# Moving two quarters of an input projection from one attention stage to the next

## The chip, the cores and the metric

The kernel runs on one core of a Trainium2 chip. Its time is the device time in microseconds (us). The kernel before took 1106.88 us, the median of three runs (1105.16 to 1109.57). The engines are named as the profile names them: PE multiplies matrices, PEld loads its weights, DVE does vector work, ACT does activations and copies, POOL gathers and does small vector work, and SP issues most of the DMA.

## The reference

One decoder layer is applied to a prompt of 512 tokens and to eight sequences that decode eight tokens each.

```python
z = h @ w_in                                   # one projection, 1024 -> 2048
u, q, k, v = jnp.split(z, [512, 1024, 1536], axis=-1)
y_pool = _pool_mix(u_ext, pos0, w_pool, pool_scale)   # windows 2/4/8/16, a 128x128 map per group
y_attn = attend(q, k, v)                       # prompt: causal blocks; sample: paged cache, 4096 rows
mix = jnp.concatenate([y_pool, y_attn], axis=-1) @ w_out
x = x + gt1 * mix
x = x + gt2 * _hier_moe(h2, ...)               # 32 experts, two for each token
```

For a decoding sequence the attention reads 4096 keys from a paged cache, picks three blocks of 256 keys, and takes softmax weights over these and the new keys. Everything is float32.

## The kernel before, in words

Each engine runs an instruction list of its own, written out by hand; semaphores join them. After the start (modulation, norm, the first projections) come eight batches b = 0 to 7, one for each decoding sequence (`pe_batch`, `act_batch`, `dve_batch`). A batch has two stages.

Scores: the sequence's keys come in eight chunks of 1 MB, c = 0 to 7, points ("q", 0) to ("q", 7). For each chunk PE makes eight matmuls (L1301), DVE adds the position bias and reduces a maximum (L889, L892), and ACT sums the scores of each block (L625). PE may go to chunk c only when ACT has summed chunk c-2, since two PSUM banks alternate. After chunk 7 DVE picks the blocks in a chain of small operations that ends in `ebias` (L901 to L914).

Values: ACT takes the exponentials of a chunk (L643), PE transposes them (L1329), ACT copies the transpose back (L633), and PE multiplies it with the chunk of values (L1309). The transposes of chunk g+1 stand ahead of the products of chunk g; after these comes the point ("v", g). The new keys' part (L1335) and the turn of the result (L1341) end the batch.

Keys and values share eight ring slots of 1 MB. A slot's next load is issued by SP (keys L315, values L331) when PE has used what stands in it (`kv_used`), so the values of chunk c are asked for once its scores are made, and the next batch's keys once its values are multiplied.

Between the points stands other work, called by `extra` after the chunk's own. In batches 0 to 3 this is the prompt: one 512-column quarter of `w_in` in each (u, q, k, v in this order), in four pieces m = 0 to 3 of 16 matmul records each (L1395, in batch 3 L1398). The table `z_at` says at which point PE makes a piece, `z_out_at` at which point ACT copies it out of its bank (L702). Two banks alternate; PE waits for the copy of piece m-2 before piece m. Batch 3 also has the last quarter of the modulation (L1234 and L1351), head norms (L1280; DVE L857 and L858), and the pooling map of four groups g (L1380 and L1381), scaled and copied by ACT (L693 and L694). The pooling weights are read over a part of the normed prompt hP, so that their DMA (L705) is issued by ACT behind the copy of the last piece, and the first pooling matmul waits for it.

In batches 4 to 7 the prompt's own attention and output projection stand between the points (L1412, L1429, L1444, L1454, L1463). Ahead of batch 4 ACT issues seven DMAs (L711 to L717). After batch 7 come the routing and 64 or fewer blocks of experts. Their weights, three times 2 MB for an expert, stream through the ring: SP asks for a matrix when PE has used the one two experts back (L347).

Of the kernel before, what the change touches and what calls it, by code (L numbers as in the profile page):

```python
# [47 lines left out]
def build_kernel(nc, d, o):  # L48
# [4 lines left out]
    with ctx:  # L53
# [508 lines left out]


        z_at = [{("q", 3): (0,), ("q", 5): (1,), ("q", 6): (2,), ("q", 7): (3,)}] * 2
        z_at += [{("q", 1): (0,), ("q", 3): (1,), ("q", 5): (2,), ("q", 7): (3,)}] * 2
        z_out_at = {("q", 4): (0,), ("q", 6): (1,), ("q", 7): (2,), ("s", 0): (3,)}
        points = [("q", c) for c in range(NCH)] + [("v", c) for c in range(NCH)]
        at_point = {p_: x for x, p_ in enumerate(points)}
        after = dict(zip(points[:-1], points[1:]))
# [14 lines left out]
        def _(act):  # L584
# [10 lines left out]
            def head_square(i):  # L595
                x = pieces[i][0]
                act.activation(hsq[i][:, 0:x.shape[1]], x, ACT.Square).then_inc(s["hsq"], 1)

            def head_root(i):
                w = pieces[i][0].shape[1]  # L600
                act.wait_ge(s["hsum"], i + 1)
                act.activation(hrt[i][:, 0:w], hbank[i][:, 0:w], ACT.Sqrt, scale=1.0 / HD, bias=C["eps"])\
                    .then_inc(s["hroot"], 1)
# [64 lines left out]
            for b in range(4):  # L668
                def tiles_out(kind, c):
                    if (b, kind, c) in late_at:  # L670
                        j = late_at[b, kind, c]
                        act.wait_ge(s["ada_part"], 5 + j)
                        for h in range(2):
                            act.activation(late_parts[h], B[7][:, 256 * h:256 * h + 256], ACT.Copy).then_inc(s["ada_copied"], 1)
                    for i in root_at.get((b, kind, c), ()):
                        head_root(i)
                    if (b, kind, c) in square_at:
                        if b == 1:

                            act.wait_ge(s["pooled"], 4)  # L680
                            act.wait_ge(s["stored"], 3 * 16)
                            act.wait_ge(s["zP_out"], 8)
                        if (b, kind, c) == (2, "v", 2):

                            act.wait_ge(s["ada_part"], 4 + 7)
                            act.wait_ge(s["zP_out"], 12)
                        for i in square_at[b, kind, c]:
                            head_square(i)
                    if b == 3 and kind == "v" and 3 <= c < 7:

                        g = c - 3
                        act.wait_ge(s["ypool"], g + 1)
                        act.activation(mP[:, g, :], B[5 + g % 2][:, :], ACT.Copy, scale=pscale[:, g:g + 1])  # L693
                        act.activation(mS[:, g, :], B[7 - 4 * (g % 2)][:, 0:NS], ACT.Copy, scale=pscale[:, g:g + 1])\  # L694
                            .then_inc(s["ypool_out"], 1)
                    for m in z_out_at.get((kind, c), ()):
                        act.wait_ge(s["zP"], 4 * b + m + 1)
                        if b == 3 and m == 0:

                            act.wait_ge(s["normed"], 6)  # L700
                        dst = (uX[:, m, HIST:HIST + NP], qP[:, m, :], kP[:, m, :], vP[:, m, :])[b]
                        act.activation(dst, zbank[m][:, :], ACT.Copy).then_inc(s["zP_out"], 1)  # L702
                        if b == 3 and m == 3:

                            act.dma_start(wpool, d["w_pool"].rearrange("g p n -> p g n")).then_inc(s["wpool_in"], 16)  # L705
                act_batch(b, tiles_out)
            act.wait_ge(s["zP_out"], 16)

# [506 lines left out]
        def _(pe):  # L1215
# [15 lines left out]
            def ada_part(bank, w):  # L1231
                for k in range(KT):
                    j = k % 4
                    last = pe.matmul(bank[32 * j:32 * j + 32, :], scT[:, NSEQ * k:NSEQ * k + 32], w[:, k, :], start=k < 4, stop=k >= 4)  # L1234
                last.then_inc(s["ada_part"], 1)
# [32 lines left out]
            def head_sum(i):  # L1268
                w = pieces[i][0].shape[1]
                pe.wait_ge(s["hsq"], i + 1)  # L1270
                if i == 1:

                    pe.wait_ge(s["hroot"], 1)
                if i in (5, 8, 9):

                    pe.wait_ge(s["hroot"], 8 if i > 5 else 4)
                if i in (4, 7):

                    pe.wait_ge(s["ada_done"], 2 + 4 + (6 if i == 4 else 7))
                pe.matmul(hbank[i][:, 0:w], C["heads"], hsq[i][:, 0:w], start=True, stop=True).then_inc(s["hsum"], 1)  # L1280
# [63 lines left out]
            for b in range(4):  # L1344
                def tiles(kind, c):

                    if (b, kind, c) in cols_at:
                        j = cols_at[b, kind, c]
                        pe.wait_ge(s["ada_copied"], 4 + 2 * j + 2)
                        for i in range(4):  # L1350
                            last = pe.matmul(B[7][:, NSEQ * i:NSEQ * (i + 1)], late_parts[i // 2][:, 128 * (i % 2):128 * (i % 2) + 128],  # L1351
                                             C["sel"], start=True, stop=True)
                        last.then_inc(s["ada_cols"], 1)
                    if (b, kind, c) in late_at:
                        j = late_at[b, kind, c]
                        pe.wait_ge(slot_full[late_slot[j]], 16 * late_nth[j])
                        pe.wait_ge(s["ada_done"], 6 + j)
                        if j == 6:

                            pe.wait_ge(s["hroot"], 6)  # L1360
                        if j == 7:

                            pe.wait_ge(s["hroot"], 10)
                        ada_part(B[7], slot[late_slot[j]])
                    if (b, kind, c) in sum_at:
                        pe.wait_ge(s["zP_out"], 4 * b + 4 * (kind == "v"))

                        pe.wait_ge(s["new_out"], b + 1)
                        for i in sum_at[b, kind, c]:
                            head_sum(i)  # L1370
                    if b == 3 and kind == "v" and 2 <= c < 6:

                        g = c - 2
                        if g == 0:
                            pe.wait_ge(s["pooled"], 4)
                            pe.wait_ge(s["zP_out"], 16)
                            pe.wait_ge(s["wpool_in"], 16)
                        if g >= 2:
                            pe.wait_ge(s["ypool_out"], g - 1)
                        pe.matmul(B[5 + g % 2][:, :], wpool[:, g, :], uX[:, g, HIST:HIST + NP], start=True, stop=True)  # L1380
                        pe.matmul(B[7 - 4 * (g % 2)][:, 0:NS], wpool[:, g, :], uxs[:, g, :, HIST:US], start=True, stop=True)\  # L1381
                            .then_inc(s["ypool"], 1)
                    for m in z_at[b].get((kind, c), ()):
                        if m == 0 and b:
                            pe.wait_ge(s["w2_full"], 16 * b)
                            pe.wait_ge(s["zP_out"], 4 * b)
                        if m == 1 and b >= 2:

                            pe.wait_ge(s["hroot"], 4 * b - 4)
                        if m >= 2:  # L1390
                            pe.wait_ge(s["zP_out"], 4 * b + m - 1)
                        zw = w2 if b else slot[4]
                        for k in range(KT):
                            if b < 3:
                                last = pe.matmul(zbank[m][:, :], zw[:, k, 128 * m:128 * m + 128], hP[:, k, :],  # L1395
                                                 start=k == 0, stop=k == KT - 1)
                            else:
                                last = pe.matmul(zbank[m][:, :], hP[:, k, 128 * m:128 * m + 128], w2[:, k, :],  # L1398
                                                 start=k == 0, stop=k == KT - 1)
                        last.then_inc(s["zP"], 1)  # L1400
                pe_batch(b, tiles)
            pe.wait_ge(s["ypool_out"], 4)

# [304 lines left out]
```

## Time and profile before

| what | value |
| --- | --- |
| median of three runs | 1106.88 us |
| the profiled execution's own time | 1105.24 us |
| its span | 1103.3 us |
| PE busy | 895.2 us, 81% |
| DVE, ACT, POOL busy | 30%, 29%, 11% |
| DMA, mean | 374 GB/s |
| granted PE clock, mean | 0.956 |

The rest of the profiled time, 1.94 us, lies outside the span. A share of busy time is a mean over stages that differ: up to some 600 us the kernel works through the batches and the routing, and after that through the experts. Times in the rows are us from the span's start, where they are not marked ns.

### The profile page before, as it was taken

The numbers are of one execution on the slowest core, as the hardware profiler recorded it, in microseconds if no ns is written. First come the engines' busy times: TensorE is split into PE (matmuls) and PEld (weight loads), VectorE is DVE, ScalarE is ACT, GpSimd is POOL, SyncE is SP. The second block draws the span as 40 slices with busy tenths as digits, with TensorE's granted clock in tenths as the row PEclk, the third lists the DMA queues.
The fourth block names the chain that finished last, engine by engine and source line by source line (L and its number), as shares of the span: only waits on it lengthen the run. The fifth ranks groups of instructions, "written<-read, shape, count | busy, mean of one in ns | idle before, by whom it ended". The sixth has DMA issues, their size and how long they took to land. (4 is left out here: it accounts for less than half of the span.)

```text
span 1103.3 us, 19436 instructions
## 1 busy us (share of the span) xinstructions
PE 895.2 (81%) x7120; PEld 457.0 (41%) x7120; DVE 325.6 (30%) x732; ACT 318.6 (29%) x983; POOL 118.0 (11%) x184
## 2 busy tenths in 40 slices
PE   5679999998977888889857997777787777777774
PEld 2224535353434435343534554344344434443443
DVE  0442232263666584525472100000000000000008
ACT  3222615362546456343631111111111011111111
POOL 0000112000000000000322211111111111111110
PEclk9889999998989999989986999999999999999996
DMA  9999999999699986799895999999999999999976
GB/s 371 417 404 391 354 395 401 394 370 383 208 391 393 345 302 221 248 389 339 329 405 210 427 425 425 426 426 428 424 428 428 425 427 426 428 425 426 425 301 193
DMA packets 110149, 413.08 MB, mean 374 GB/s; under 512 B 16539, under 2 KB 21276, under 8 KB 94850
## 3 DMA queue, kind: packets, MB, share of 16 engines
q1 hardware_dynamic: 101026, 391.15, 89.8%
q10 hardware_dynamic: 3712, 11.82, 2.8%
q0 software_dynamic: 5344, 9.26, 2.2%
q8 instruction: 38, 0.62, 0.2%
q14 instruction: 29, 0.24, 0.1%
HBM read 400.02 MB, written 20.20 MB: 381 GB/s over the span
## 5 line engine op out<-in xcount | busy, mean ns | idle before, releaser
L1563 PE MATMUL bank<-ring,big 128*64 128x256 f32 x2048 | 235.7, 384 | 72.7 <-DMA ring<-in_w_up 42.3
L1563 PEld LDWEIGHTS bank<-ring,big 128*64 128x64 f32 x2048 | 149.0, 138 | 171.6 <-DMA ring<-in_w_up 54.1
L1584 PE MATMUL bank<-ring,big 128*64 128x512 f32 x512 | 116.9, 598 | 15.2 <-ACT big L806 15.2
L804 ACT ACTIVATE big<-bank 128x256 f32<-128x256 f32 x32 | 12.3, 385 | 387.4 <-PE bank L1563 387.4
L1156 DVE TENSOR_TENSOR big<-big,bank 128x256 f32<-128x256 f32 x32 | 13.5, 421 | 297.8 <-ACT big L804 297.8
L625 ACT ACTIVATE big<-bank 128x256 f32<-128x256 f32 x128 | 47.9, 380 | 149.2 <-DVE big L889 142.1
L1301 PE MATMUL bank<-ring,part 128*32 128x512 f32 x512 | 71.2, 643 | 10.5 <-ACT big L625 10.5
L889 DVE TENSOR_TENSOR big<-bank,cst 128x512 f32<-128x512 f32 x64 | 44.0, 688 | 99.1 <-PE bank L1301 98.7
L1309 PE MATMUL bank<-ring,big 128*16 128x128 f32 x2048 | 71.2, 282 | 0.3
L643 ACT ACTIVATE big<-big,ebias 128x256 f32<-128x256 f32 x128 | 63.4, 499 | 15.9 <-DVE ebias L914 15.9
L1160 DVE COPY big<-bank 128x512 f32<-128x512 f32 x32 | 22.1, 692 | 150.9 <-PE bank L1584 150.9
L1584 PEld LDWEIGHTS bank<-ring,big 128*64 128x64 f32 x512 | 34.2, 136 | 77.3 <-issue 54.6
L455 POOL DMA_INDIRECT big<-h2d,topi x35 | 36.9, 1053 | 263.1 <-PE bank L1550 260.6
L1329 PE MATMUL bank<-cst,big 128*128 128x128 f32 x256 | 42.7, 295 | 21.1 <-ACT big L643 20.9
L1309 PEld LDWEIGHTS bank<-ring,big 128*16 128x16 f32 x2048 | 51.8, 99 | 13.2 <-issue 11.3
L1395 PE MATMUL bank<-hP,wbuf 128*128 128x512 f32 x128 | 57.0, 598 | 0.0
L1329 PEld LDWEIGHTS bank<-cst,big 128*128 128x128 f32 x256 | 29.9, 149 | 40.4 <-ACT big L643 29.6
L491 POOL DMA_INDIRECT y<-big,topi x31 | 31.8, 1025 | 138.8 <-DVE big L1160 138.8
L892 DVE TENSOR_REDUCE bmax<-big 128x2 f32<-128x512 f32 x64 | 43.9, 686 | 2.2
L441 POOL TENSOR_SCALAR hP<-hP,modT 128x512 f32<-128x512 f32 x8 | 12.4, 1565 | 229.3 <-DVE hP L1007 229.3
L1395 PEld LDWEIGHTS bank<-hP,wbuf 128*128 128x128 f32 x128 | 23.7, 190 | 31.8 <-issue 30.1
L633 ACT ACTIVATE big<-bank 128x256 f32<-128x256 f32 x64 | 24.1, 376 | 29.9 <-PE bank L1329 29.7
(304 smaller groups left out, 994.5 us busy)
## 6 DMA issues: line engine op xcount, KB each, us to landing
ring<-in_kT SPq DMA_DIRECT2D x256, 256.0 KB, 7.5
ring<-in_v SPq DMA_DIRECT2D x256, 256.0 KB, 7.6
ring<-in_w_gate SPq DMA_DIRECT2D x32, 2048.0 KB, 27.4
ring<-in_w_up SPq DMA_DIRECT2D x32, 2048.0 KB, 27.6
ring<-in_w_down SPq DMA_DIRECT2D x32, 2048.0 KB, 27.3
ring<-in_w_ada SPq DMA_DIRECT2D x12, 2048.0 KB, 14.0
ring<-in_w_in SPq DMA_DIRECT2D x4, 2048.0 KB, 25.7
wbuf<-in_w_in SPq DMA_DIRECT2D x3, 2048.0 KB, 9.9
```

The source lines that it names most:

```text
L455: pool.indirect_dma_start(Xg[p], None, h2d, bass.IndirectOffsetOnAxis(gix[p][:, :], 0), bounds_check=2 * NT - 1, oob_is_err=False).then_in ...
L491: pool.indirect_dma_start(y2, bass.IndirectOffsetOnAxis(six[p][:, :], 0), Yo[p], None, bounds_check=4 * NT - 1, oob_is_err=False)\
L625: ins = act.activation(unused[2 * (c % 4) + n], B[c % 2][:, BLK * n:BLK * (n + 1)], ACT.Copy, accum_out=gsum[:, 2 * c + n:2 * c + n + 1])
L643: act.activation(L[:, BLK * n:BLK * (n + 1)], L[:, BLK * n:BLK * (n + 1)], ACT.Exp, bias=ebias[:, n:n + 1], accum_out=esum[:, n:n + 1]).th ...
L889: dve.tensor_tensor(L[:, CH * c:CH * (c + 1)].rearrange("p (n k) -> p n k", n=2), sc, jb, ALU.add)\
L892: ins = dve.tensor_reduce(bmax[:, 2 * c:2 * c + 2], L[:, CH * c:CH * (c + 1)].rearrange("p (n k) -> p n k", n=2), AX.X, ALU.max)
L1301: last = pe.matmul(B[c % 2][32 * j:32 * j + 32, :], qst[:, j, :], kslot[c][:, :, j, :], start=True, stop=True)
L1309: last = pe.matmul(B[4][32 * j:32 * j + 16, 0:128], PT[:, t, 16 * j:16 * j + 16], rhs, start=t == 0, stop=t == 32)
L1329: last = pe.transpose(B[g % 2][:, 128 * t:128 * t + 128], L[:, a:a + 128], C["ident"])
L1395: last = pe.matmul(zbank[m][:, :], zw[:, k, 128 * m:128 * m + 128], hP[:, k, :], start=k == 0, stop=k == KT - 1)
L1563: last = pe.matmul(B[1 + w][64 * f:64 * f + 64, 0:256], xv[:, c, h, :], wv[:, k, 256 * f:256 * f + 256], start=k == 0, stop=k == KT - 1)
L1584: last = pe.matmul(B[4 + p][64 * h:64 * h + 64, :], av[:, c, f, :], wv[:, k, 512 * h:512 * h + 512], start=k == 0, stop=k == FF // 128 - 1)
```

## The change

The tables for z get an entry for each batch. Batches 0 to 2 keep theirs. In batch 3 piece 0 stays at ("q", 1), piece 1 goes from ("q", 3) to ("q", 6), piece 2 from ("q", 5) to ("v", 0), and piece 3 from ("q", 7) to ("v", 1). The copies go to ("q", 4), ("q", 7), ("v", 1) and ("v", 2). The four pooling maps go one point later on PE, from ("v", 2) to ("v", 5) to ("v", 3) to ("v", 6), and so do their copies on ACT. No instruction is added or taken away.

```diff
-        z_at += [{("q", 1): (0,), ("q", 3): (1,), ("q", 5): (2,), ("q", 7): (3,)}] * 2
-        z_out_at = {("q", 4): (0,), ("q", 6): (1,), ("q", 7): (2,), ("s", 0): (3,)}
+        z_at += [{("q", 1): (0,), ("q", 3): (1,), ("q", 5): (2,), ("q", 7): (3,)},
+                 {("q", 1): (0,), ("q", 6): (1,), ("v", 0): (2,), ("v", 1): (3,)}]
+        z_out_at = [{("q", 4): (0,), ("q", 6): (1,), ("q", 7): (2,), ("s", 0): (3,)}] * 3
+        z_out_at += [{("q", 4): (0,), ("q", 7): (1,), ("v", 1): (2,), ("v", 2): (3,)}]
...
-                    if b == 3 and kind == "v" and 3 <= c < 7:
-                        g = c - 3
+                    if b == 3 and kind == "v" and 4 <= c < 8:
+                        g = c - 4
                         act.wait_ge(s["ypool"], g + 1)
...
-                    for m in z_out_at.get((kind, c), ()):
+                    for m in z_out_at[b].get((kind, c), ()):
...
-                    if b == 3 and kind == "v" and 2 <= c < 6:
-                        g = c - 2
+                    if b == 3 and kind == "v" and 3 <= c < 7:
+                        g = c - 3
                         if g == 0:
                             pe.wait_ge(s["pooled"], 4)
                             pe.wait_ge(s["zP_out"], 16)
```

## Rows read from the trace of the kernel before

**Rows 1.** The page's head.
```profile
span 1103.3 us, 19436 instructions
```

**Rows 2.** The chain that ended last: start us, us, what.
```profile
591.85 9.34 PE bank L1563 x64
...
656.31 6.93 PE bank L1563 x64
663.26 26.15 DMA ring<-in_w_up
```

**Rows 3.** Waits of SP's queue from 585 to 600 us: total, times, longest.
```profile
SPq L347 <- PE bank L1563: 42.5, 1, 42.5
```

**Rows 4.** Waits of PE from 260 to 560 us, the two largest.
```profile
PE bank L1329 <- ACT big L643: 20.3, 11, 5.7
PE bank L1301 <- ACT big L625: 8.9, 5, 6.1
```

**Rows 5.** PE's timeline in batch 3: start, us, what, idle before and its releaser.
```profile
266.48 1.92 PE L1301 MATMUL bank<-ring,part 128*32 128x512 f32 x16
268.33 7.13 PE L1398 MATMUL bank<-wbuf,hP 128*128 128x512 f32 x16
275.40 1.06 PE L1301 MATMUL bank<-ring,part 128*32 128x512 f32 x8
276.28 1.90 PE L1234 MATMUL bank<-ring,tblS 128*32 128x512 f32 x16
278.00 1.04 PE L1301 MATMUL bank<-ring,part 128*32 128x512 f32 x8
279.45 7.13 PE L1398 MATMUL bank<-wbuf,hP 128*128 128x512 f32 x16 [0.41 <-ACT vP L702]
286.51 1.07 PE L1301 MATMUL bank<-ring,part 128*32 128x512 f32 x8
...
288.50 1.07 PE L1301 MATMUL bank<-ring,part 128*32 128x512 f32 x8
289.75 7.13 PE L1398 MATMUL bank<-wbuf,hP 128*128 128x512 f32 x16 [0.19 <-ACT vP L702]
296.72 1.04 PE L1329 MATMUL bank<-cst,big 128*128 128x128 f32 x8
...
299.26 0.66 PE L1329 MATMUL bank<-cst,big 128*128 128x128 f32 x4 [0.35 <-ACT big L643]
...
302.42 1.13 PE L1380 MATMUL bank<-uxr,hP 128*128 128x512 f32 x2
```

**Rows 6.** ACT's timeline in batch 3.
```profile
268.34 0.38 ACT L625 ACTIVATE big<-bank 128x256 f32<-128x256 f32 x1 [6.06 <-DVE big L889]
...
294.13 0.51 ACT L643 ACTIVATE big<-big,ebias 128x256 f32<-128x256 f32 x1 [1.14 <-DVE ebias L914]
```

**Rows 7.** PE's timeline in batch 6, where its scores end.
```profile
467.05 1.07 PE L1301 MATMUL bank<-ring,part 128*32 128x512 f32 x8 [0.45 <-ACT big L625]
473.82 2.10 PE L1329 MATMUL bank<-cst,big 128*128 128x128 f32 x8 [5.71 <-ACT big L643]
475.85 1.52 PE L1309 MATMUL bank<-ring,big 128*16 128x128 f32 x32
```

**Rows 8.** Windows: stretch, length, PE, PEld, DVE, ACT and POOL busy, PEclk, DMA share, GB/s.
```profile
252.20:258.40 6.20, 6.18 (x21) 1.78 (x21) 1.82 (x4) 1.22 (x6) 0.00 (x0) 0.50 1.06 386
275.00:290.00 15.00, 14.40 (x75) 5.43 (x74) 4.61 (x8) 4.16 (x16) 0.00 (x0) 1.00 0.56 195
...
473.80:477.00 3.20, 3.17 (x36) 2.38 (x40) 0.00 (x0) 2.98 (x13) 0.00 (x0) 0.52 1.05 394
```

**Rows 9.** The DMA view's issues by line: KB each, median us to landing.
```profile
hP<-in_w_pool ACTq DMA_DIRECT2D x1, 256.0 KB, 2.7
...
out_kT<-kS ACTq DMA_DIRECT2D x1, 128.0 KB, 7.5
```

**Rows 10.** ACT's queue ahead of batch 4.
```profile
318.80 4.16 ACTq L717 DMA_DIRECT2D out_v<-vP  x1
```

## The prediction

> **What bounds the kernel now.** I read the page's head first [rows 1], then the chain of waits from its end backwards [rows 2]. From 663.26 us on it is the stream of expert weights, a DMA wait of some 26 to 28 us for each pair of experts, with PE's work between. Before 663 it is PE: each expert's products follow those of the last, back to the first expert at 591.85, and before that the routing. So the end is a DMA stream, and the question is what starts it. SP's waits say it: its queue sat 42.5 us until PE had made the first expert's gate products [rows 3], with the ring full. The stream's second part starts when PE gets there, and whatever moves PE's arrival at the first expert moves the end one for one.
>
> Then PE's arrival itself. Between 260 and 560 us the waits of PE are for ACT and DVE alone [rows 4]; no wait on a key or value load is among them. So in batches 3 to 7 the loads are in time, and PE, with the softmax and copy chains that it waits for, sets the pace. That is against a first look at the DMA: from 275 to 290 us its share falls to 0.56 [rows 8], since the slots come free late, behind the pieces of the projection. This hole costs nothing as long as nobody waits for what would have been loaded in it.
>
> **The change part by part.** No instruction is added; pieces of 7.1 us (7.06 or 7.07 from start to start, as 268.33 to 275.40) move. What counts is what they cover.
>
> Scores. In the kernel before, the last scores of batch 3 end at 288.50 + 1.07 = 289.57, and piece 3 then fills PE until 296.9; the transposes start at 296.72 with no wait [rows 5]. After the change nothing stands there. What is then bare is the softmax chain: first exponential at 294.13, released by `ebias` [rows 6], 4.56 us after the scores' end, and two exponentials before PE may transpose. Batch 6 has the same point with no other work: scores end at 467.05 + 1.07 = 468.12, transposes at 473.82, a gap of 5.70 [rows 7]. I take 5.7.
>
> Before that point: piece 1 no longer stands between chunks 3 and 4. Chunk 4 needs the sums of chunk 2, which end with ACT's pair from 268.34 [rows 6], about 269.2 by the 0.38 of one activation and the read of its sum, while the scores of 2 and 3 end at 268.4 [rows 5]: a wait of 0.8. The rest of the stretch from chunk 4 to the scores' end is 289.57 - 275.40 = 14.17 in the kernel before, of which piece 2 and its wait are 286.51 - 279.04 = 7.47. It leaves 6.70, and piece 1 adds 7.07 at ("q", 6): scores end at 269.2 + 6.70 + 7.07 = 283.0. The keys are there by then: the waits show none for them before, where each chunk was used at most 10 us later, and the last key loads of this batch were issued by 258 us. That wait is not shown at the new times; I take 0 and hold it in the upper end of the range.
>
> Values. Transposes start at 283.0 + 5.7 = 288.7, that is 8.0 before the old 296.72. Pieces 2 and 3 now come behind them, 2 x 7.07 = 14.1. Net 6.1. While PE makes piece 2, ACT gets ahead with its exponentials, so the wait of 0.35 at 299.26 [rows 5] goes: 5.75, say 5.7. The 0.41 and 0.19 ahead of the pieces are in the sum already. Elsewhere in this stage PE has next to no idle time that could take the pieces in.
>
> PE's clock. A wait of 4.21 ended at 252.2, and PE was at 0.50, the 1.2 GHz level, until 258.4 [rows 8]. After the wait of 5.71 in batch 6 it was there for 3.2 us (0.52), the eight transposes taking 2.10 instead of the 1.04 at full clock [rows 5, 7]. Half of a slow stretch is lost: 6.2/2 = 3.1 and 3.2/2 = 1.6. The new wait lies at the size of these two, so I take the middle, 2.3; the bounds are 0 (it stays at 2.4 GHz) and 3.1.
>
> The Trainium skill (TensorE: Matmul & The Clock Gate, section "The HAM clock gate (the "warmup" mystery)") gives an idle PE the half rate, and says that for modelling this ramp is under 1% of a typical kernel's span. By that last sentence the term would be left out and the sum would be 6.0. The rows have it at 1.6 to 3.1 us, small against 1103 but over a quarter of what this change does, so it stays in.
>
> Pooling weights. Their DMA is issued by ACT behind piece 3's copy. With t the end of piece 3: transposes of chunk 3, ACT's copy of them, DMA issued about t + 0.75. PE has chunk 2's products, chunk 4's transposes, and chunk 3's products to make, 2 x (0.6 + 1.0), and is at the first pooling matmul at t + 3.2. The load landed 2.7 after its issue [rows 9], at t + 3.45: a wait of 0.3. In the kernel before, the matmul at 302.42 was far enough behind. The other short load of ACT's queue took 7.5 [rows 9]; then the wait would be 5.0. I take 0.3, since the ring's loads pause again while PE is in piece 3, as they did at the old place.
>
> Copies. ACT's scaled copies go one point later. The last (about 0.9 us) now stands ahead of the batch's last scaling of the result, which waits for PE's last products (some 1.4 us) anyway: 0, and at most 0.9. DVE's head norms follow `ebias` and have no wait on PE: 0.
>
> Next batch. ACT sat 4.16 us on its seventh DMA issue ahead of batch 4 [rows 10], and PE's third chunk waits for ACT's first sums, the 6.1 in [rows 4]. Key loads of batch 4 now come in another rhythm (two early, six behind piece 3), so this queue may be less crowded: 0 to 3.9 less. The last of them still come free just before batch 4, so I take 0.
>
> Sum: 5.7 + 2.3 + 0.3 = 8.3 us slower. The profiled execution took 1105.24 (span 1103.3 and 1.94 around it), which gives 1113.5; it lay 1.64 under the median, so on the median the forecast is 1106.88 + 8.3 = 1115.2.
>
> **Rivals.**
>
> Faster: the value loads are what counts. The last value slots of batch 3 come free at 283.0 instead of 289.6, and the hole of the DMA from 275 to 290 is partly filled. If the stream of loads were the bound up to the experts, 6.6 us would come back: 1100.3. It decides from the point where PE waits on a landing between 290 and 560; the kernel before has no such wait [rows 4]. Moreover the slots of batch 3's values 1 to 7 now come free later against PE's start. Chance 0.05.
>
> Hidden: PE is later by 6 to 8 us at the end of batch 3, but a stretch behind takes it in, such as the queue of DMAs ahead of batch 4 (3.9 at most) together with the clock standing better there. 8.3 - 3.9 = 4.4: 1111.3; or all of it, 1106.9. For it: PE really idles 6.1 there for ACT. Against it: that time runs from ACT's issues, which are themselves behind batch 3's end. Chance 0.15.
>
> More than the sum: the pooling weights land late (5.0 instead of 0.3), or a key chunk does: 8.3 + 4.7 = 13.0, 1119.9. For it: 256 KB on a queue beside 1 MB chunks. Chance 0.10.
>
> The forecast itself, bare softmax plus slow clock, has 0.70. Its own range is 5.7 to 5.7 + 3.1 + 1.2 = 10.0: 1112.6 to 1116.9.
>
> **How the numbers follow.** The range takes in the partly hidden case and most of the heavy one: 1109.5 to 1119.5. Outside lie the faster case, the fully hidden one, and the tail of the heavy one, some 0.17. Half a per cent is 5.5 us, about what a measurement can tell from no change: 1112.4 and above is slower. The forecast gives 0.66 of its 0.70 to slower, the heavy case 0.10, the hidden one 0.02; same takes 0.04 and 0.13. Slower 0.78, same 0.17, faster 0.05.
>
> **What would show it.** In the changed profile, PE's idle time before the first transposes of batch 3 is about 5.7 us, ended by ACT's exponential; eight transposes take near 2.1 us and PEclk is 0.5 there. Batch 3's last turn (L1341) starts some 8 us later than before, and so do the first expert's products and the last load. PE's waits up to 560 us still name no ring load. The DMA's hole moves from 275 to 290 into the time of pieces 2 and 3. The prediction is wrong if the delay at the end of batch 3 is there but has shrunk at the first expert, if PE waits for `hP<-in_w_pool`, or if the first products of the values start with no wait.

## The result, and the profile after

The changed kernel took 1115.25 us, the median of seven runs (1113.49 to 1120.93), against 1106.53 for the kernel before in seven runs (1105.16 to 1109.57). The ratio is 1.0083, 95% interval 1.006 to 1.0106: 9.2 us slower (6.6 to 11.7); the two medians by themselves differ by 8.7. The forecast was 1115.2.

The profiled execution took 1115.81 us, 10.6 more than the one before. Its page begins:

```profile
span 1113.9 us, 19436 instructions
...
PE 898.6 (81%) x7120; PEld 459.6 (41%) x7120; DVE 325.8 (29%) x732; ACT 318.7 (29%) x983; POOL 118.2 (11%) x184
```

The same instructions: of the 10.6 us of span that were added, 3.4 are PE's busy time, by a slower clock (0.953 for 0.956 in the mean), and the rest is time in which PE stood. Lines of the code moved down by two. PE's timeline in batch 3 answers to [rows 5]:

```profile
257.75 7.13 PE L1400 MATMUL bank<-wbuf,hP 128*128 128x512 f32 x16
264.82 1.92 PE L1303 MATMUL bank<-ring,part 128*32 128x512 f32 x16
267.66 1.06 PE L1303 MATMUL bank<-ring,part 128*32 128x512 f32 x8 [0.92 <-ACT big L627]
...
273.00 7.11 PE L1400 MATMUL bank<-wbuf,hP 128*128 128x512 f32 x16
280.05 1.06 PE L1303 MATMUL bank<-ring,part 128*32 128x512 f32 x8
286.82 2.10 PE L1331 MATMUL bank<-cst,big 128*128 128x128 f32 x8 [5.71 <-ACT big L645]
288.85 1.91 PE L1311 MATMUL bank<-ring,big 128*16 128x128 f32 x32
290.68 8.18 PE L1400 MATMUL bank<-wbuf,hP 128*128 128x512 f32 x16
298.70 0.60 PE L1331 MATMUL bank<-cst,big 128*128 128x128 f32 x4
299.23 1.07 PE L1311 MATMUL bank<-ring,big 128*16 128x128 f32 x32
300.23 7.13 PE L1400 MATMUL bank<-wbuf,hP 128*128 128x512 f32 x16
...
311.97 1.10 PE L1382 MATMUL bank<-uxr,hP 128*128 128x512 f32 x2 [1.59 <-DMA hP<-in_w_pool]
...
323.05 0.33 PE L1343 MATMUL bank<-cst,part 128*128 128x128 f32 x1 [0.49 <-ACT part L660]
```

The reader is to see three things. Ahead of the transposes at 286.82 PE stands 5.71 us, where in the kernel before they followed piece 3 with no wait. Behind this wait all is slow for a while: transposes 2.10 instead of 1.04, products 1.91 instead of 1.07, piece 2 8.18 instead of 7.13, together 2.95. And the first pooling matmul waits 1.59 for its weights.

The end follows PE. The chain of waits, as [rows 2], has the first expert at 602.42, 10.57 later than before, and the first wait for a weight transfer 10.56 later:

```profile
602.42 9.32 PE bank L1565 x64
...
666.87 6.93 PE bank L1565 x64
673.82 26.24 DMA ring<-in_w_up
```

PE's waits from 260 to 570 us still name no ring load, as [rows 4]; the only DMA in the list is that of the pooling weights:

```profile
PE bank L1331 <- ACT big L645: 25.8, 12, 5.7
PE bank L1303 <- ACT big L627: 10.5, 6, 6.8
PE bank L1414 <- DVE ring L974: 5.5, 4, 1.9
PE bank L1343 <- ACT part L660: 2.4, 5, 0.5
PE bank L1382 <- DMA hP<-in_w_pool: 1.6, 1, 1.6
```

And the hole in the loads has moved. The windows of the changed kernel (columns as in [rows 8]) show 275 to 290 at a DMA share of 0.85, where it was 0.56, and 285 to 310 at 0.39, where it was 0.69 (the last line is the kernel before). In steps of 10 us the share was under 0.8 from 275 to 305 in the kernel before and from 285 to 315 in the changed one: as long, and deeper, 0.40 at the least against 0.54.

```profile
275.00:290.00 15.00, 9.29 (x52) 4.41 (x54) 7.96 (x17) 6.72 (x23) 0.00 (x0) 0.87 0.85 310
285.00:310.00 25.00, 23.18 (x176) 12.66 (x180) 16.62 (x11) 8.70 (x32) 0.00 (x0) 0.86 0.39 125
...
285.00:310.00 25.00, 24.38 (x268) 13.98 (x270) 20.89 (x25) 16.69 (x58) 0.00 (x0) 1.00 0.69 231
```

### The profile page after: what moved, and what is told of

Its sections match the earlier page's. It is cut to its first block and busy times, and to the rows that moved or that the text cites. A ratio compares the mean times of both kernels' runs of the same rounds, so it can differ in the third digit from the quotient of the medians.

```text
span 1113.9 us, 19436 instructions
## 1 busy us (share of the span) xinstructions
PE 898.6 (81%) x7120; PEld 459.6 (41%) x7120; DVE 325.8 (29%) x732; ACT 318.7 (29%) x983; POOL 118.2 (11%) x184
```

## The experiments

Each was timed beside the kernel before, whose median was 1106.1 to 1106.7 us there, and ratios are to it. The changed kernel, +9.2 us (6.6 to 11.7), was timed apart from them, so a comparison with it is one of two ratios.

**One piece back over the softmax chain.**

```diff
-                 {("q", 1): (0,), ("q", 6): (1,), ("v", 0): (2,), ("v", 1): (3,)}]
+                 {("q", 1): (0,), ("q", 6): (1,), ("q", 7): (2,), ("v", 1): (3,)}]
-        z_out_at += [{("q", 4): (0,), ("q", 7): (1,), ("v", 1): (2,), ("v", 2): (3,)}]
+        z_out_at += [{("q", 4): (0,), ("q", 7): (1,), ("s", 0): (2,), ("v", 2): (3,)}]
```

> The changed kernel with piece 2 at (q, 7) instead of (v, 0), so that a piece again stands between the last scores and the transposes of batch 3; piece 3 stays at (v, 1), the pooling maps stay one point late. Theory (the bare softmax chain, 5.7 us, and the slow clock behind it, some 2.9 us, are the loss): both go, and what is left against the kernel before is the wait for the pooling weights (1.6 us) and a wait of some 0.9 us ahead of chunk 4, less 0.5 to 0.9 of small waits that went: 1 to 3 us above the kernel before, and PE's wait before the transposes under 0.5 us. Rival (what costs is that pieces stand among the values, so that the last value slots come free late and the next loads with them): one of two pieces is still there, so about half of the 8.7 us remains, 4 to 5 us above the kernel before.

Measured: 1108.94 us, ratio 1.0012 (0.9995 to 1.003), so +1.3 us (-0.6 to +3.3). PE's timeline in batch 3 of this kernel:

```profile
281.23 1.06 PE L1303 MATMUL bank<-ring,part 128*32 128x512 f32 x8
282.22 7.13 PE L1400 MATMUL bank<-wbuf,hP 128*128 128x512 f32 x16
289.19 1.04 PE L1331 MATMUL bank<-cst,big 128*128 128x128 f32 x8
...
303.72 1.10 PE L1382 MATMUL bank<-uxr,hP 128*128 128x512 f32 x2 [0.26 <-DMA hP<-in_w_pool]
```

The transposes come with no wait and at full speed, and nearly all of the loss is gone, with piece 3 still among the values. The rival's 4 to 5 us lie outside the interval.

**Only the last piece moved.** The tables of batch 3, written out for this batch alone, against the kernel before:

```diff
-z_at:     {("q", 1): (0,), ("q", 3): (1,), ("q", 5): (2,), ("q", 7): (3,)}
+          {("q", 1): (0,), ("q", 3): (1,), ("q", 5): (2,), ("v", 0): (3,)}
-z_out_at: {("q", 4): (0,), ("q", 6): (1,), ("q", 7): (2,), ("s", 0): (3,)}
+          {("q", 4): (0,), ("q", 6): (1,), ("q", 7): (2,), ("v", 1): (3,)}
```

> The kernel before with only piece 3 moved, from (q, 7) to (v, 0); pieces 1 and 2 and the pooling maps stay where the kernel before has them. Theory: the softmax chain of batch 3 is as bare as in the changed kernel, so all of the loss comes back with one piece moved: 5.7 plus a clock loss of 1.5 to 3 plus 1 to 2 for the pooling weights, 8 to 11 us above the kernel before, with the same wait of 5.7 us ahead of the transposes. Rival (pieces among the values free slots late): one piece instead of two, about half, 4 to 5 us above.

Measured: 1116.13 us, ratio 1.0082 (1.0062 to 1.0101), +9.1 us (6.9 to 11.2). The whole loss is there with one piece moved by one point. PE's timeline in batch 3:

```profile
287.19 1.07 PE L1303 MATMUL bank<-ring,part 128*32 128x512 f32 x8
293.97 2.10 PE L1331 MATMUL bank<-cst,big 128*128 128x128 f32 x8 [5.71 <-ACT big L645]
```

These two together settle the place: what costs is an empty point ("q", 7), not how many pieces stand among the values.

**PE kept busy while it waits.**

```diff
+                    if b == 3 and (kind, c) == ("q", 7):
+                        pe.wait_ge(s["zP_out"], 4 * b + 1)
+                        for k in range(6):
+                            pe.matmul(B[6][:, :], hP[:, k, 0:128], w2[:, k, :], start=k == 0, stop=k == 5)
                 pe_batch(b, tiles)
```

> The changed kernel with six additional matmul calls (12 records, some 5.3 us) at (q, 7) of batch 3, into the bank that piece 2 overwrites later; their result is not used. PE is busy in the softmax chain's time but makes nothing useful. Theory: the chain's length is unchanged, the transposes still come 5.7 us after the scores, but PE's clock does not fall, and the eight transposes take 1.04 instead of 2.10 us, piece 2 7.1 instead of 8.2: 2 to 3 us faster than the changed kernel. Rival (the clock falls in any case, or its loss is hidden later): no change against the changed kernel.

Measured: 1112.35 us, ratio 1.0045 (1.0028 to 1.0061), +5.0 us, against +9.2 for the changed kernel: about 4 us faster, by two ratios whose intervals just meet. PE's timeline in batch 3:

```profile
281.32 5.42 PE L1406 MATMUL bank<-wbuf,hP 128*128 128x512 f32 x12
287.11 0.65 PE L1331 MATMUL bank<-cst,big 128*128 128x128 f32 x4 [0.37 <-ACT big L645]
288.09 0.66 PE L1331 MATMUL bank<-cst,big 128*128 128x128 f32 x4 [0.33 <-ACT big L645]
289.67 7.13 PE L1400 MATMUL bank<-wbuf,hP 128*128 128x512 f32 x16
```

The chain is as long as ever, 281.39 to 287.11 = 5.7 from the scores' end, and everything behind it is at full speed. Work that is thrown away buys back the clock term. Its size is less sure than the 4 us look. In the two profiles the time from the first transposes to the turn is 32.59 here (287.11 to 319.70) and 36.23 in the changed kernel. Of these 3.6 us, 1.3 are the wait for the pooling weights (0.29 against 1.59), which this edit doesn't touch; some 2.3 are left for the clock.

**Pooling weights early.**

```diff
-        wpool = hP[:, 4, :].rearrange("p (g n) -> p g n", g=4)
+        wpool = ring[:, 5 * U:5 * U + 512].rearrange("p (g n) -> p g n", g=4)
-                        if b == 3 and m == 3:
+                        if b == 3 and m == 0:
```

> The changed kernel with the pooling weights in a free part of the ring (slot 5, past the last modulation quarter) and their DMA issued at (q, 4) of batch 3, ahead of their use by 30 us. Theory: PE's wait of 1.59 us for them goes and nothing takes its place: 1.6 us faster than the changed kernel. Rival (the wait only covers another, such as ACT's copies or the value transposes behind it): PE waits for something else there, under 0.5 us faster.

Measured: 1113.58 us, ratio 1.0063 (1.0041 to 1.0085), +7.0 us, 2.2 less than the changed kernel, but the intervals overlap. The wait is gone from the trace. It is not shown that it costs 1.59 in most executions: with the weights at the old place it was 0.26, 0.31 and 0.29 in the profiles of the three kernels above, where the load took 2.7 us; in the changed kernel's profile it took 4.0.

```profile
311.15 1.13 PE L1382 MATMUL bank<-uxr,ring 128*128 128x512 f32 x2
```

**A delay of known size.** Against the kernel before:

```diff
+                    if b == 3 and (kind, c) == ("v", 0):
+                        pe.wait_ge(s["zP_out"], 4 * b + 3)
+                        for k in range(8):
+                            pe.matmul(B[6][:, :], hP[:, k % 4, 0:128], w2[:, k, :], start=k == 0, stop=k == 7)
                 pe_batch(b, tiles)
```

> The kernel before with eight additional matmul calls (16 records, 7.1 us, as many as one piece) on PE at (v, 0) of batch 3, their result unused; every piece stays where the kernel before has it, and the softmax chain stays covered. It gives PE a delay of known size with no bare wait ahead of it. Theory (the end follows PE one for one from batch 3 on): 7.1 us above the kernel before, 6 to 9. Rival (a part of a delay in batch 3 is taken in behind it, by ACT's DMA issues ahead of batch 4 or the weight stream): clearly less, 3 to 4 us.

Measured: 1112.18 us, ratio 1.0052 (1.0033 to 1.0071), +5.8 us (3.7 to 7.9). The interval takes in the theory's 7.1 and, at its lower edge, the rival's 4, so the time alone doesn't tell the two apart. In its trace batch 3 took 62.20 from piece 0 to the turn against 55.69, 6.5 more. How much of a delay reaches the end is read off all kernels together, further down.

**The outputs out of ACT's full queue.** Against the kernel before, the two issues of 1 MB each moved from ahead of batch 4 to a point in it:

```diff
-            act.dma_start(o["kT"]..., kP[:, :, :]).then_inc(s["stored"], 16)
-            act.dma_start(o["v"]..., vP[:, :, :]).then_inc(s["stored"], 16)
...
+                if (b, kind, c) == (4, "v", 1):
+                    act.dma_start(o["kT"]..., kP[:, :, :]).then_inc(s["stored"], 16)
+                    act.dma_start(o["v"]..., vP[:, :, :]).then_inc(s["stored"], 16)
```

> The kernel before with the two output DMAs of the prompt's keys and values (1 MB each) issued by ACT at (v, 1) of batch 4 and not ahead of batch 4. Theory (ACT's queue is full there: 4.2 us on the seventh issue, and PE's wait of 6.1 us hangs on it, with a slow clock behind): PE's wait falls to about 2 us; 4 to 7 us faster than the kernel before. Rival (the queue is full because the transfers ahead of it are slow, and some other issue or load takes the wait over, or the outputs block ACT at the later place): within 1 us of the kernel before.

Measured: 1105.92 us, ratio 0.9992 (0.9974 to 1.0009): nothing. The theory fell. PE's waits from 255 to 570 us of this kernel:

```profile
PE bank L1330 <- ACT big L643: 20.5, 12, 5.7
PE bank L1302 <- DMA ring<-in_kT: 5.3, 1, 5.3
```

and PE's timeline in batch 4:

```profile
317.89 1.07 PE L1302 MATMUL bank<-ring,part 128*32 128x512 f32 x8 [1.36 <-ACT big L625]
...
333.02 1.94 PE L1302 MATMUL bank<-ring,part 128*32 128x512 f32 x8 [5.32 <-DMA ring<-in_kT]
```

The wait of 6.1 for ACT at the third chunk became 1.36, and four chunks later PE stood 5.32 for the keys. In batch 4 two limits lie within some 5 us of each other, and the trace of the kernel before shows only the one that came first.

**The same cover in another batch.** Batch 6 has the bare chain in the kernel before [rows 7]. Against it:

```diff
-        mix_at = {(6, "v", 0): 0, (6, "v", 2): 1, ...
+        mix_at = {(6, "q", 7): 0, (6, "v", 2): 1, ...
```

> The kernel before with the first product of the second half of the output projection (eight records, 3.7 us) at (q, 7) of batch 6 instead of (v, 0), with its addition on DVE behind the block choice as before: the same step as the change in the other direction, covering a softmax chain that is bare. Theory: PE's wait of 5.7 us there falls to 2.0 or less, and its clock stays up in some executions: 3.7 us faster, up to 5.3. Rival (the second half of the weights of the output projection, asked for at (q, 2) of batch 6, is not there yet, and PE waits for it and holds up the values): within 1 us, or slower.

Measured: 1104.63 us, ratio 0.9978 (0.9963 to 0.9993), 2.4 us faster (0.8 to 4.1). Between theory and rival. PE's timeline in batch 6:

```profile
466.82 1.07 PE L1301 MATMUL bank<-ring,part 128*32 128x512 f32 x8 [0.45 <-ACT big L625]
472.61 6.30 PE L1463 MATMUL bank<-hP,ring 128*128 128x512 f32 x8 [4.73 <-issue]
478.75 1.04 PE L1329 MATMUL bank<-cst,big 128*128 128x128 f32 x8
```

The product's weights were asked for at 461.27 and took 11.3 us, so PE stood 4.73 for them inside the chain's time and then made the product at the slow clock. The transposes come later than before, but at full speed and with one product done. In this execution the two sides cancel: from turn to turn batch 6 took 51.53 us against 51.21 in the kernel before. The profiled execution (1105.75) was slower than the median of its own kernel, so where the 2.4 us of the median come from is not shown.

**Both of these.** The edits of the last two together.

> The kernel before with both: the two output DMAs at (v, 1) of batch 4 and the first product at (q, 7) of batch 6. The pieces of the projection stay as the kernel before has them. Theory: the two gains add, since both are time of PE's chain: 8 to 12 us faster than the kernel before. Rival (the loads become the bound once PE runs ahead): less than the sum of the two runs alone, with waits of PE for ring loads in batches 5 to 7.

Measured: 1104.67 us, ratio 0.9978 (0.9959 to 0.9997), 2.4 us faster. The theory's 8 to 12 us fell: the outputs add nothing, as alone. A wait for a key load is there, as the rival says, but in batch 4 (2.50 us), not in batches 5 to 7.

**The weights in two halves.** Against the kernel with the product at ("q", 7) of batch 6:

```diff
-                            act.dma_start(ring[:, 5 * U:6 * U], d["w_out"][1]).then_inc(s["wo_full1"], 16)
+                            w_ = d["w_out"][1].rearrange("p (k n) -> p k n", k=4)
+                            act.dma_start(wo[1][:, :, 0:512], w_[:, :, 0:512]).then_inc(s["wo_full1"], 16)
+                            act.dma_start(wo[1][:, :, 512:1024], w_[:, :, 512:1024]).then_inc(s["wo_full0"], 16)
...
+                    if m == 4:
+                        pe.wait_ge(s["wo_full0"], 32)
```

> The kernel with the first product of the second half of the output projection at (q, 7) of batch 6, and the load of its weights cut in two transfers of 1 MB, the columns of the products 0 to 3 first; those of 4 to 7 are waited for ahead of product 4. In the run with one transfer of 2 MB PE waited 4.7 us for it and the product ran at the slow clock (6.3 us). Theory (a product that is ready covers the chain): the first transfer lands near the end of the scores, PE's wait at (q, 7) falls under 1 us, what is bare of the 5.7 us is 2 or less, and the clock stays up: 4 to 5.5 us faster than the kernel before, about 2 us faster than with one transfer. Rival (two transfers of 2 KB pieces share the queue and the first half is no earlier): the wait of PE stays above 3 us and the time is that of the run with one transfer.

Measured: 1105.65 us, ratio 0.998 (0.9966 to 0.9994). The rival held: the wait was 4.47 in the profile. The first half landed 11.0 us after its issue and the second 15.5, where the whole had taken 11.3.

**Halves and outputs.**

> The same, and the two output DMAs of the prompt's keys and values at (v, 1) of batch 4 instead of ahead of batch 4. Alone they gave nothing, because PE then waited 5.3 us for a key load in batch 4. Theory (batch 4 is bound by both, ACT's queue and the key loads): no more than 1 us from the run before. Rival (the key load's wait was of that one execution): 3 us or more below it.

Measured: 1104.43 us, ratio 0.9974 (0.9956 to 0.9992), 2.9 us faster (0.9 to 4.9). It is the fastest of all by its ratio, though no interval tells it from the last three. Its median is 1.2 us under that of the run before, so neither theory nor rival is decided by the times. The key load's wait came again, though, 3.39 us in batch 4: with the 5.32 and 2.50 above it is there in all three kernels with the outputs moved, so it isn't of one execution. The profiled execution had what the plan was after, at a span of 1099.7 us: the first half landed 7.1 us after its issue, and batch 6 took 46.83 from turn to turn against 51.21. PE's timeline in batch 6:

```profile
467.90 3.67 PE L1468 MATMUL bank<-hP,ring 128*128 128x512 f32 x8 [0.56 <-issue]
473.05 0.66 PE L1332 MATMUL bank<-cst,big 128*128 128x128 f32 x4 [1.48 <-ACT big L643]
```

## Why the prediction was right

Each step is set beside the trace, in the order of the prediction.

- Scores. The end was put at 283.0; it came at 281.11, but piece 0 had begun 1.67 earlier (257.75 for 259.42; the slow clock at the start of the batch lasted less long in this execution). From piece 0 on it is 23.36 against 30.15 in the kernel before, 6.8 less, where 6.6 was forecast. The wait ahead of chunk 4 was 0.92, forecast 0.8. No wait for a key.
- The bare chain. 5.71 us, forecast 5.7, read off batch 6 [rows 7]. The first two experiments, on ("q", 7), show that the loss hangs on it.
- Pieces among the values. Transposes to the batch's turn took 36.23 (286.82 to 323.05) where they took 18.39 before; 14.1 of the 17.8 more are the pieces. The rest is the slow clock and the pooling weights, less 0.8 of small waits and gaps that went, the forecast's 0.35 among them.
- Clock. 2.95 in the trace, forecast 2.3 out of 0 to 3.1; the run with PE kept busy shows that the wait brings it on. The same sum over the lines behind the same wait gives 1.60 in the kernel with only the last piece moved and 2.04 in that with the pooling weights early, so 2.95 is the most of three. The Trainium skill (TensorE: Matmul & The Clock Gate, section "The HAM clock gate (the "warmup" mystery)") says that for modelling this ramp is under 1% of a typical kernel's span. The trace agrees for the kernel as a whole, 2.95 in 1114. Left out by that sentence, the term would have taken with it 2.95 of the 10.6 us between the two profiled executions.
- Pooling weights. 0.3 was the forecast; the changed kernel's profiled execution had 1.59, and three other kernels 0.26 to 0.31. The term is small, and its size varies. The prediction contradicts itself here: its sum holds a wait of PE for `hP<-in_w_pool`, and such a wait is also among its signs of being wrong. The wait came, so by its own words one sign stands against it; what that sign could test is only whether the wait stays at 0.3, and in this execution it did not. The 7.5 us that it took for the heavy case is not the price of a load: `out_kT<-kS` in [rows 9] is a store.
- One for one. From piece 0 to the turn of batch 3 the changed kernel took 65.30 against 55.69: 9.6, forecast 8.3. Less the 1.67, the turn was 7.9 later. Batch 4 then added 2.5 (turn to turn 70.63 against 68.12), which the forecast had at 0: 0.8 at ACT's queue, whose seventh issue took 4.20 as before but whose others took up to 0.82, and 1.4 from the clock, which fell at a wait of 2.50 where in the kernel before it did not. From there to the first expert nothing was added or lost: 10.5 later at the next turns, 10.57 at the first expert and 10.56 at the first weight transfer that is waited for.

One pair of executions is a weak proof of one for one, because PE's clock also falls or stays up in later batches without regard to the change. In the kernel with the known delay batch 5 took 65.08 us, and in the kernel before 68.32, behind waits of 2.61 and 2.62 us. So its delay, 5.1 us at the turn of batch 3, was 0.5 at the turn of batch 5 and 4.2 at the first weight transfer. All six kernels together say more. The table sets the time from piece 0 to the turn of batch 3, in the one profiled execution, beside the whole time by its ratio; both are us above the kernel before.

| kernel | batch 3, piece 0 to turn | whole kernel |
| --- | --- | --- |
| changed | +9.6 | +9.2 |
| one piece back over the chain | +0.2 | +1.3 |
| only the last piece moved | +6.9 | +9.1 |
| PE kept busy | +6.0 | +5.0 |
| pooling weights early | +7.1 | +7.0 |
| a delay of known size | +6.5 | +5.8 |

What batch 3 loses, the kernel loses, to within 2.2 us. Closer than that it is not shown.

So the sum was right in its mechanism: a bare chain, a slow clock behind it, and an end that follows. That its value came within 0.1 of the median is luck: the terms are off by 0.7 to 2.5 us where they are off, and single executions of the changed kernel are 7 us apart.

The rival that says faster, by value slots that come free earlier, was half true and worth nothing. The DMA's share from 275 to 290 rose from 0.56 to 0.85, and nobody waited for what it brought. The prediction was too sure in one point, though it was not tested by this change: "no wait on a load" was read as a long way to that bound. In batch 4 the way is short. With ACT's queue relieved, PE ran into the key loads at once, in three kernels of three.

## What to carry to other kernels

Work that fills a known latency of another engine (here a softmax chain of 5.7 us between two matmul stages) is worth its cover, not its own time: move it past the latency and the whole latency comes back, with the slow clock behind it. Look for the same latency bare elsewhere in the same trace: it gives the price before anything is built, and it names a next place to put work. Such a place can be worth less than its price: covering batch 6 gave 2.4 us where 3.7 to 5.3 were expected. To cover a latency, the filler must be ready when it starts; a filler that waits for its own weights covers with idle time.

## What the runs showed of the hardware

- After waits of 2.5 to 2.8 us PE's clock fell in some executions and not in others. The wait of 2.50 in batch 4 of the changed kernel was followed by products at 1.91 instead of 1.07; its like, 2.56 in the kernel before, was not. In batch 5 it was 0.55 of full speed for 3.8 us behind a wait of 2.62 in the kernel before, and 1.00 behind 2.61 in the kernel with the known delay (the last two lines, in this order). The first two lines are from PE's timeline of the changed kernel in batch 4:

```profile
357.02 0.66 PE L1331 MATMUL bank<-cst,big 128*128 128x128 f32 x4 [2.50 <-ACT big L645]
...
359.05 1.91 PE L1311 MATMUL bank<-ring,big 128*16 128x128 f32 x32
...
415.18 2.10 PE L1329 MATMUL bank<-cst,big 128*128 128x128 f32 x8 [2.62 <-ACT big L643]
...
418.20 0.66 PE L1329 MATMUL bank<-cst,big 128*128 128x128 f32 x4 [2.61 <-ACT big L643]
```

- A transfer of 2 MB took 11.3 us to land beside value loads. Cut in two halves on the same queue, the first half landed after 11.0 us in one execution and 7.1 in another, the second after 15.5 and 11.8. The two kernels also differ in where the outputs are issued, and what made the difference is not shown.
- The load of 256 KB for the pooling weights took 2.6 or 2.7 us in ten profiles and 4.0 in that of the changed kernel, enough to turn a wait of 0.3 into one of 1.59. Issued 39 us ahead of its use and into the ring, it took 7.9, and nobody waited for it.
